# Twelve of twenty modulation chunks multiplied in two single-pass halves, with a four-column stationary operand

### What does this kernel compute?

```python
mod_l = jnp.split((jax.nn.silu(c) @ ada_w[layer] + ada_b[layer])[:, None, :], 6, axis=-1)
mod_c = jnp.split(jax.nn.silu(c_ctx) @ ada_w[layer] + ada_b[layer], 6, axis=-1)
h_lat = _modulate(xl, mod_l[0], mod_l[1])
y_lat, y_ctx = _conformer_mlstm_mixer(h_lat, h_ctx, ...)   # 4 heads, two directions, a 31-tap convolution
xl = xl + mod_l[2] * y_lat
```

### What was edited?

Of each round's chunks all but the last are now cut: the first of two, the first two of three, twelve in all (`CUT`). For a cut chunk ACT copies each slot of 128 x 2048 to `parts` rounded (`later_lead`), DVE subtracts (`later_rest`), and `cut_product` multiplies lead and rest of each block with four stationary columns, `silu_cut`: the lead and the rest of silu(c) and silu(c_ctx). The result has four rows; the turn becomes four float32 matmuls with a 4 x 2 matrix of ones and zeros (`ada_sum`) that adds the rows of lead and rest. Two halves are buffered: half 0 and half 1 each have one place, free when the product of the cut chunk before has read it.

A slot of a cut chunk is free for the next DMA when its rest is made, no longer after the product, so SP waits on `ada_rest` there; the ring's DMAs up to slot 60 are issued by unrolled code. In the convolution seven taps of each block of channels are now made as soon as its input is there, so 73 of 124 precede the loop and 51 stand in it, in groups of four.

```diff
+    silu_cut = nc.alloc_sbuf_tensor("silu_cut", [P, KD, 4], F32R)
...
     assert STARTS[-1] == LATER
+    CUT = [n for i in range(2 * HEADS_M) for n in range(STARTS[i], STARTS[i + 1] - 1)]
+
+    def cut_slot(n, half):
+
+        return 2 * CUT.index(n) + half
+
+    def cut_halves(n, half):
+
+        at = cut_slot(n, half) % 2 * 2 * SLOT
+        return [parts[:, at + a * SLOT:at + (a + 1) * SLOT] for a in range(2)]
+
+    def later_lead(act, n, half):
+
+        m, slot = cut_slot(n, half), BASE["ada_later"] + 2 * n + half
+        act.eng.wait_ge(weights_ready[slot % NS], 16 * (slot // NS + 1))
+        if m >= 2:
+            slots_read(act.eng, "ada_later", 2 * CUT[m // 2 - 1] + half + 1)
+        nc.scalar.activation(cut_halves(n, half)[0], ring[:, slot % NS, :], ACT.Copy).then_inc(sem("ada_lead"), 1)
+
+    def later_rest(dve, n, half):
+
+        m, slot = cut_slot(n, half), BASE["ada_later"] + 2 * n + half
+        dve.eng.wait_ge(sem("ada_lead"), m + 1)
+        lead, rest = cut_halves(n, half)
+        nc.vector.tensor_tensor(rest, ring[:, slot % NS, :], lead.bitcast(F32), ALU.subtract).then_inc(sem("ada_rest"), 1)
+
+    def slot_free(sp, slot):
+
+        n = (slot - BASE["ada_later"]) // 2
+        if 0 <= n < LATER and n in CUT:
+            sp.wait_ge(sem("ada_rest"), cut_slot(n, (slot - BASE["ada_later"]) % 2) + 1)
+        else:
+            sp.wait_ge(slot_read, slot + 1)
+
+    def cut_product(pe, n, bank):
+
+        for half in range(2):
+            m = cut_slot(n, half)
+            pe.eng.wait_ge(sem("ada_rest"), m + 1)
+            assert pe.slots.n == BASE["ada_later"] + 2 * n + half
+            pe.slots.n += 1
+            lead, rest = (a.rearrange("p (k c) -> p k c", k=4) for a in cut_halves(n, half))
+            for k in range(4):
+                c = silu_cut[:, 4 * half + k, :]
+                nc.tensor.matmul(ps[0:4, bank, :], c, lead[:, k, :], start=(half == 0 and k == 0), stop=False)
+                mm = nc.tensor.matmul(ps[0:4, bank, :], c, rest[:, k, :], start=False, stop=(half == 1 and k == 3))
+            mm.then_inc(slot_read, 1)
...
-    def ada_turn(pe, n, cols, turned):
+    def ada_turn(pe, n, cols, turned, rows=2):
         for j in range(4):
-            mm = nc.tensor.transpose(cols[:, 2 * j:2 * j + 2], h[0:2, 4 + n % 4, j * P:(j + 1) * P], ident[0:2, 0:2])
+            if rows == 4:
+                mm = nc.tensor.matmul(cols[:, 2 * j:2 * j + 2], h[0:4, 4 + n % 4, j * P:(j + 1) * P],
+                                      col("ada_sum")[0:4, :], start=True, stop=True)
+            else:
+                mm = nc.tensor.transpose(cols[:, 2 * j:2 * j + 2], h[0:2, 4 + n % 4, j * P:(j + 1) * P], ident[0:2, 0:2])
         mm.then_inc(turned, 1)
...
-    def ada_row_out(act, n, bank, row):
-
-        nc.scalar.activation(h[0:2, 4 + n % 4, :], ps[0:2, bank, :], ACT.Copy).then_inc(row, 1)
+    def ada_row_out(act, n, bank, row, rows=2):
+
+        nc.scalar.activation(h[0:rows, 4 + n % 4, :], ps[0:rows, bank, :], ACT.Copy).then_inc(row, 1)
...
             pe.eng.wait_ge(sem("ada_later_row"), n if COUNTS[i - 1] == 3 else n - 1)
-        ada_product(pe, (7, 4, 7)[j])
+        (cut_product(pe, n, (7, 4, 7)[j]) if n in CUT else ada_product(pe, (7, 4, 7)[j]))
     def later_turn(pe, n):
         pe.eng.wait_ge(sem("ada_later_row"), n + 1)
-        ada_turn(pe, n, later_columns(n), sem("ada_later_turned"))
+        ada_turn(pe, n, later_columns(n), sem("ada_later_turned"), 4 if n in CUT else 2)
     def later_row_out(act, n, i):
         slots_read(act.eng, "ada_later", 2 * (n + 1))
         if n >= 4:
             act.eng.wait_ge(sem("ada_later_turned"), n - 3)
-        ada_row_out(act, n, (7, 4, 7)[n - STARTS[i]], sem("ada_later_row"))
+        ada_row_out(act, n, (7, 4, 7)[n - STARTS[i]], sem("ada_later_row"), 4 if n in CUT else 2)
...
             ins.then_inc(sem("m_ecol_ready"), 1)
+            for half in range(2):
+                later_lead(act, 0, half)
             for i in range(2 * HEADS_M):
                 hd, d = i // 2, i % 2
                 eng.wait_ge(sem("m_scores_done"), i + 1)
@@ -725,8 +780,16 @@
                 ins.then_inc(sem("m_decay_ready"), 1)
                 if d == 0 and hd:
                     squares_of(act, hd - 1)
-                for n in range(STARTS[i], STARTS[i + 1]):
+                for n in range(STARTS[i] + 1, STARTS[i + 1] - 1):
+                    for half in range(2):
+                        later_lead(act, n, half)
+                for n in range(STARTS[i], STARTS[i + 1] - 1):
                     later_row_out(act, n, i)
+                if i + 1 < 2 * HEADS_M:
+                    later_lead(act, STARTS[i + 1], 0)
+                later_row_out(act, STARTS[i + 1] - 1, i)
+                if i + 1 < 2 * HEADS_M:
+                    later_lead(act, STARTS[i + 1], 1)
             warm(act, ACT.Sqrt)
             squares_of(act, HEADS_M - 1)
             act.settle()
...
             eng.wait_ge(sem("m_borders_ready"), 1)
+            eng.wait_ge(sem("silu_lead"), 1)
+            nc.vector.tensor_tensor(silu_cut[:, :, 2:4], silu_c[:, :, :], silu_cut[:, :, 0:2].bitcast(F32), ALU.subtract)
             eng.wait_ge(sem("table_ready"), 16)
-            for b in range(4):
-                for c in range(2):
-                    C.rest(dve, 2 * b + C.buffers + c)
...
-            order = [(t, b) for t in range(TAPS) for b in range(4)]
-            last = [0] * 4
+            made, last, begun = [0] * 4, [0] * 4, []
             def taps(n):
-                for t, b in order[:n]:
+                for _ in range(n):
+                    b = min(begun, key=lambda b: (made[b], b))
+                    t = made[b]
+                    if t == TAPS:
+                        return
+                    made[b] += 1
                     o = u[:, b, :].rearrange("p (s t) -> p s t", s=2)
                     i = u0[:, b, :, t:t + T]
                     if t == 0:
@@ -798,8 +859,18 @@
                         dve.settle(last[b])
                         last[b] = dve.add(nc.vector.scalar_tensor_tensor(o, i, cw[:, b, t:t + 1], o,
                                                                          ALU.mult, ALU.add))
-                del order[:n]
-
+
+            for b in range(4):
+                for c in range(2):
+                    C.rest(dve, 2 * b + C.buffers + c)
+                eng.wait_ge(sem("conv_gate_ready"), b + 1)
+                nc.vector.tensor_tensor(u0[:, b, :, PAD:PAD + T],
+                                        ps[:, 2 * (b % 2), :].rearrange("p (s t) -> p s t", s=2),
+                                        sg[:, b, :].rearrange("p (s t) -> p s t", s=2), ALU.mult)\
+                  .then_inc(sem("conv_in_ready"), 1)
+                eng.wait_ge(sem("conv_in_ready"), b + 1)
+                begun.append(b)
+                taps(7)
             f, g_ = slice(0, 4), slice(64, 68)
             ctx_r, lat_r = slice(T - 1, None, -1), slice(NTOK - 1, T - 1, -1)
...
             taps(10)
-            each = -(-len(order) // (4 * HEADS_M))
+            each = -(-(4 * TAPS - sum(made)) // (4 * HEADS_M))
+            for half in range(2):
+                later_rest(dve, 0, half)
             for i in range(2 * HEADS_M):
...
+                for n in range(STARTS[i] + 1, STARTS[i + 1] - 1):
+                    for half in range(2):
+                        later_rest(dve, n, half)
                 taps(each)
                 eng.wait_ge(sem("m_decay_ready"), i + 1)
                 for j in range(4):
...
+                if i + 1 < 2 * HEADS_M:
+                    later_rest(dve, STARTS[i + 1], 0)
                 eng.wait_ge(sem("m_h_done"), i + 1)
                 if i == 0:
                     eng.wait_ge(sem("m_ecol_ready"), 1)
@@ -890,6 +967,8 @@
...
+                if i + 1 < 2 * HEADS_M:
+                    later_rest(dve, STARTS[i + 1], 1)
             dve.settle()
             nc.vector.tensor_copy(small[:, 60:61], u[:, 3, 0:1]).then_inc(sem("conv_done"), 1)
             eng.wait_ge(sem("ada_later_turned"), LATER)
...
-                sp.wait_ge(slot_read, n + 1 - NS)
+            rolled = (BASE["ab_out"] + 2 * NS - 1) // NS
+            for n in range(NS, rolled * NS):
+                slot_free(sp, n - NS)
                 sp.dma_start(ring[:, n % NS, :], stream[n]).then_inc(weights_ready[n % NS], 16)
-            sp.dma_start(tab[:, NFIRST:NRES], table[:, NFIRST:NRES]).then_inc(table_ready, 16)
-
-            with sp.Fori(3, used // NS) as r:
+                if n == BASE["ab_gates"]:
+                    sp.dma_start(tab[:, NFIRST:NRES], table[:, NFIRST:NRES]).then_inc(table_ready, 16)
+
...
+    put("ada_sum", np.concatenate([eye[0:2, 0:2], eye[0:2, 0:2]]))
```

(26 more changed lines are left out.)

### What does the profiler show before the change?

How to read it: one execution, slowest core, us unless ns; L and a number is a source line. 1 busy time by engine, 2 the same in 40 slices (tenths; PEclk the granted TensorE clock), 3 DMA queues, 4 the chain that set the end, 5 groups by cost and what they waited for, 6 DMA issues and landing times.

```text
span 2908.1 us, 39040 instructions
## 1 busy us (share of the span) xinstructions
PE 2763.4 (95%) x14244; PEld 2186.5 (75%) x14244; DVE 1906.6 (66%) x2485; ACT 1521.6 (52%) x2203; POOL 17.8 (1%) x19
## 2 busy tenths in 40 slices
PE   7999989999988989987999998899999999999997
PEld 2843367888754689976999875788888888888886
DVE  2564455554225767566554547498898989889896
ACT  3322234232235544445444426487787878778785
POOL 0000000000000000000000100000000000000000
PEclk9999999999999999999999999899999999999999
DMA  6346612222222134522454320298988989889893
GB/s 237 108 150 228 231 58 87 94 95 101 87 72 73 47 142 174 182 80 87 174 189 175 145 102 30 105 368 349 363 345 336 371 349 360 336 340 374 343 367 144
DMA packets 80643, 581.51 MB, mean 200 GB/s; under 512 B 8848, under 2 KB 10128, under 8 KB 10128
## 3 DMA queue, kind: packets, MB, share of 16 engines
q1 hardware_dynamic: 80528, 579.90, 52.9%
HBM read 578.82 MB, written 1.05 MB: 199 GB/s over the span
## 4 chain that ended last, share of the span: by engine, by line
PE 88%; DVE 8%; ACT 3%; issue 1%; DMA 0%; ACTq 0%; SPq 0%; DVEq 0%
PE ps L2374 7%; PE ps L2372 7%; PE ps L2373 7%; PE ps L275 7%; PE ps L277 7%; PE ps L276 7%; PE ps L369 6%; PE ps L2399 4%; PE ps L2401 4%; PE ps L2400 3%; PE ps L1032 3%; PE ps L1031 3%; PE ps L1030 3%; DVE parts L250 2%; PE ps L294 1%; PE ps L295 1%
## 5 line engine op out<-in xcount | busy, mean ns | idle before, releaser
L250 DVE TENSOR_TENSOR parts<-ring,parts 128x1024 fp32r<-128x1024 f32 x294 | 357.5, 1224 | 427.0 <-ACT parts L241 413.5
L241 ACT ACTIVATE parts<-ring 128x1024 fp32r<-128x1024 f32 x294 | 307.7, 1054 | 450.5 <-PE ps L277 207.3
L275 PE MATMUL ps<-parts 128*128 128x256 f32 (+1 forms) x1472 | 476.1, 323 | 7.2 <-DVE arena L1105 5.4
L276 PE MATMUL ps<-parts 128*128 128x256 f32 (+1 forms) x1472 | 469.1, 319 | 0.0
L277 PE MATMUL ps<-parts 128*128 128x256 f32 (+1 forms) x1472 | 469.0, 319 | 0.0
L2583 DVE TENSOR_TENSOR parts<-ring,parts 128x1024 fp32r<-128x1024 f32 x280 | 334.2, 1220 | 15.8 <-ACT parts L2437 1.6
L2437 ACT ACTIVATE parts<-ring 128x1024 fp32r<-128x1024 f32 x280 | 292.2, 1060 | 67.6 <-PE ps L2374 60.5
L275 PEld LDWEIGHTS ps<-parts 128*128 128x128 f32 x1472 | 280.1, 190 | 32.5 <-DVE arena L1105 9.4
L2372 PE MATMUL ps<-parts 128*128 128x512 f32 x752 | 298.5, 397 | 0.0
L276 PEld LDWEIGHTS ps<-parts 128*128 128x128 f32 x1472 | 280.2, 190 | 21.0 <-issue 1.2
L277 PEld LDWEIGHTS ps<-parts 128*128 128x128 f32 x1472 | 280.2, 190 | 19.3
(11 more groups left out here) (395 smaller groups left out, 4762.8 us busy)
## 6 DMA issues: line engine op xcount, KB each, us to landing
ring<-in_stream_dram SPq DMA_DIRECT2D x380, 1024.0 KB, 4.8
h<-in_stream_dram SPq DMA_DIRECT2D x112, 1024.0 KB, 5.0
arena<-in_stream_dram SPq DMA_DIRECT2D x56, 1024.0 KB, 4.9
x<-in_x_dram SPq DMA_DIRECT2D x1, 2048.0 KB, 13.6
tab<-in_table_dram SPq DMA_DIRECT2D x1, 1724.5 KB, 9.2
out_dram<-x SPq DMA_DIRECT2D x1, 1024.0 KB, 4.8
tab<-in_table_dram SPq DMA_DIRECT2D x1, 184.5 KB, 2.5
arena<-in_table_dram SPq DMA_DIRECT2D x1, 144.0 KB, 14.4
```

Of the source, the lines that this page charges most:

```text
L241: nc.scalar.activation(self.w_lead[:, self.buffer(g)], units(ring[:, n % NS, :])[:, g % UPS], ACT.Copy)\
L250: nc.vector.tensor_tensor(self.w_rest[:, self.buffer(g)], units(ring[:, n % NS, :])[:, g % UPS], self.w_lead[:, self.buffer(g)].bitcast(F3 ...
L275: nc.tensor.matmul(dst, wl[:, k, :], xl, start=(k == 0), stop=False)
L276: nc.tensor.matmul(dst, wl[:, k, :], xr, start=False, stop=False)
```

### How fast was the old version?

| | |
|---|---|
| median of three runs | 2915.62 us (2914.74 to 2916.0) |
| profiled execution | 2909.98 us |
| its span | 2908.1 us |
| span of the head loop, first L632 to last L648 | 177.98 to 359.4 us |
| PE busy over the span | 2763.4 us (95%) |
| DVE, ACT busy | 1906.6 us (66%), 1521.6 us (52%) |

### What did the forecast say?

PE bound the kernel before (95% busy); after, the chain of rests, mask addition, exponentials and leads: -1.5 us without the clock, +4.5 for it, +3.0 on 2909.98, so 2913.0; median 2918.6, range 2906 to 2928.

### What happened to the run time?

Run time stayed within half a per cent, up by 0.28%.

| | before | after |
|---|---|---|
| median | 2912.07 us (17 runs, 2907.97 to 2916.0) | 2921.53 us (17 runs, 2919.26 to 2925.11) |
| ratio | | 1.0028, 95% interval 1.0021 to 1.0035 |
| profiled execution, span | 2909.98, 2908.1 us | 2921.87, 2920.1 us |
| first L878 (L955) of the loop to the eighth | 161.99 us | 172.56 us |

The change makes the kernel slower by 0.28%. The 17 runs of before include the three that stood ahead of the prediction, and their median is 3.5 us lower.

What follows compares the result with a forecast made beforehand.

Steps and rivals of the forecast that it cites:

- A cut chunk costs 3.6 us of PE: Head loop: 16 fp32r products at 0.225 us replace a 6.9 us float32 chunk; twelve chunks save 39.6 us of PE.
- rival 4: Head loop: a four-column fp32r product runs at the float32 pace, 3.4 us a half; some +21 us, 2940; chance 0.05.
- A turn costs 0.90 us: Head loop: eight recorded instructions at 0.112 us replace four transposes at 0.28 us; twelve turns give 7.4 us back.
- Rival 2: Head loop: turns as cheap as transposes and no fall of the clock; -9 us, 2906.7; chance 0.14.
- Leads 1.94, rests 2.2 to 2.29: Head loop, per slot of 2048 elements: ACT's lead takes 1.94 us, DVE's rest 2.29, or 2.2 when queued.
- Odd rounds 26.7, even 18.1 without the clock: Head loop, chain of waits: odd rounds 1.7 us longer than 25.0, even ones 2.6 us shorter than 20.66.
- Rival 3: Head loop: leads and rests hide and PE stays the bound; -32 us, 2883.5; chance 0.04.
- Round 0 a half us shorter, and 0.5 for its clock: First round of the head loop: ends at 196.9 against 197.43, 0.5 us shorter; a clock fall adds 0.5 us.
- The ring and the early taps cost nothing: DMA slots land before wanted (tightest 15.9 against 18.7 us); taps moved into stage ab lose nothing, at most 2 us a block.
- I take 1.0 us for each of four odd rounds: Odd rounds of the head loop: PE's 5.7 us gap lowers the clock, costing 1.0 us a round out of up to 1.8.
- two stretches in a row: Upper bound for the clock's price in a round of the head loop: two half-speed stretches, 3.6 us.
- Rival 1: Odd rounds: the clock stays at half speed through middle and float32 chunks, 3.6 us each; +13 us, 2928.5; chance 0.27.

Runs made afterwards that it cites:

- turn2: The change with cut chunks turned by two-row transposes, leaving the rows of the rest of silu(c) out of the sum; 2910.08 us, ratio 0.999.
- fill2: The change with six unused float32 products right behind the first chunk of odd rounds, ahead of PE's wait for the exponentials; 2916.6 us, ratio 1.0016.
- fill2turn2: The change with six unused products ahead of PE's wait for the exponentials in odd rounds, and two-row transposes as turns; 2904.37 us, ratio 0.9975.
- latefree: The change with SP waiting for the product of a cut chunk, as before, and not for its rest; 2920.51 us, ratio 1.0026.
- nocut: The change with no chunk cut, keeping early taps, groups of four taps, unrolled DMA issues and the small split of silu(c); 2910.39 us, ratio 0.9991.
- fill: The change with six unused float32 products in odd rounds before the middle chunk, behind PE's wait for the exponentials; 2922.87 us, ratio 1.0033.

### Why was the prediction right, and where it was short?

The direction of the forecast (+3.0 us) was right and the time lay in the range (2906 to 2928), but the change was clear of noise and I had called "no difference" likeliest (0.49). The sum had +3.0 us where the profiled execution has +12.0; that 2921.53 lies close to the 2918.6 I named is in part luck, of which more below. Step by step:

- *A cut chunk costs 3.6 us of PE*: 0.23 us a product at full clock. Right, also with four stationary columns; rival 4 is out.
- *A turn costs 0.90 us*: 16 instructions in 1.79 us. Right, and turn2 took back 0.62 a turn. Rival 2 is out.
- *Leads 1.94, rests 2.2 to 2.29*: 1.91 and 2.28, the second of two in a row 2.2. Right.
- *Odd rounds 26.7, even 18.1 without the clock*: 26.87 and 18.28 in fill2, 25.57 and 17.65 in fill2turn2, where 25.5 and 17.5 follow. Right. The idle stretch of PE was 5.43 us for 5.7. Rival 3 is out.
- *Round 0 a half us shorter, and 0.5 for its clock*: 0.0 in sum (199.17 against 197.43, with a start of the loop 1.8 later). Right in sum; the two parts were not told apart.
- *The ring and the early taps cost nothing*: latefree and nocut. Right.
- *"I take 1.0 us for each of four odd rounds", and nothing for the even ones*: this step failed. An odd round lost 1.5, and each even round another 1.5, because the clock also fell with no idle time at all. In an odd round it stayed low for 6.8 us, which is the prediction's own upper case of two stretches in a row. It cost less than 3.6 because some 2.8 us of it lay over idle PE; the other 4.0 us at half speed lose 2.0, and the 0.5 us of slack of half 0 leaves 1.5 (an estimate from the rows of round 3). In numbers: 4 x 1.5 + 3 x 1.5 = 10.5, and the odd rounds' chain 4 x 1.8 = 7.2, the even ones' 3 x -2.4 = -7.2, makes 10.5; the loop grew by 10.57. For the same seven rounds the prediction had 4.0 for the clock and -1.0 for the chain. I had seen that the clock fell once at the loop's start after transposes and half-height products without a real gap, and drew from it a price, but gave the even rounds, which have such work at their start, no share in it. The turns of the change add to that work, and turn2 shows that the falls of the even rounds go with them; but nocut and fill2 show that they alone do not decide. Rival 1 had the right agent and place in odd rounds, and that the fall lasts longer there, but the wrong size (3.6).
- The first mark of the loop is 1.7 us later than before, and the stretch behind the eighth 0.3 us shorter; with the 10.57 these make the 12.0 of the span. Before the loop the clock fell behind a 1.9 us wait of PE at 150 us. It fell there in nocut too, at the same place, so it is not the cut chunks; the kernel before has the same wait and kept 1.00 over 152 to 156. What decided there is open, and nocut's median shows no loss by it.

```profile
152.00:156.00 4.00, 3.91 (x12) 3.14 (x13) 3.92 (x6) 1.30 (x3) 0.00 (x0) 0.67 0.58 195
```

```profile
152.00:156.00 4.00, 4.00 (x12) 3.12 (x12) 3.57 (x6) 0.94 (x2) 0.00 (x0) 0.57 0.64 229
```

(The first line is of the change, the second of nocut.) The median I named, 2918.6, also stood on a median of three runs that 17 runs put 3.5 us lower; by the ratio I forecast 1.0010 for a measured 1.0028. The 2921.8 us that the prediction has for a full 1.8 us in each odd round is nearly the measured time, and that is luck: the odd rounds paid 1.5, the even ones paid as well, and the median it was added to was 3.5 too high.

### What carries over to other kernels?

Count the work taken from the bound engine only after walking one period of the loop through all engines in their order: 32 us of PE time were saved here and none of it arrived, since in each odd round three rests and two leads were queued between the end of one round and the middle chunk that PE waits for, and the clock took the rest. Cut only what can be prepared off that chain: eight chunks in place of twelve, and one instruction moved ahead of another, turn +0.28% into -0.38%. And price TensorE's clock from what PE does, not only from its gaps. Adding it up for this loop, the longer odd rounds and the shorter even ones cancelled, and the clock alone made the loss.

### What did the runs show of the hardware that I had not expected?

The granted clock fell to 0.50 at 231.8 us and in every even round of the change with PE busy 3.00 of each 3 us. What ran ahead was 1.79 us of turns with four rows and two columns, products of 129 columns, 64-row products and a four-row one; with the turns at 0.28 us each (turn2) it did not fall there. The turns are not the whole condition: in nocut, with such cheap turns, the clock fell once in the same place of a round (0.78 over 270 to 273, 0.65 over 273 to 276), and in fill2 it held 1.00 behind four-row turns. A busy PE row is no sign of a safe clock. Removing one cause of a fall can move it to another place in the period: in fill it left the middle chunk and turned up over the values near the end of the same round, where it cost 1.6 us.
